# Nine of eleven double turns of a gate/up stage computed as seven products of half sums

## The chip, the cores and the metric

One NeuronCore of one Trainium2 chip runs the whole program. The time is the device time of one execution in microseconds (us); three runs are given by their median. A profile is one further execution with the hardware profiler on; spans and durations in the rows come from it.

## What is computed

Two transformer blocks of depth 2 run one after the other on 512 tokens of width 1024. The change touches only feed-forwards of the second block, which has two in each of its two layers:

```python
def swiglu(x, w_gu, w_down):
    g, u = jnp.split(x @ w_gu, 2, axis=-1)
    return (jax.nn.silu(g) * u) @ w_down

def second_block(x, ffn1_w_gu, ffn1_w_down, ...):
    for l in range(DEPTH):
        x = layer_norm(ALPHA * x + 0.5 * swiglu(x, ffn1_w_gu[l], ffn1_w_down[l]), ln1_g[l], ln1_b[l])
        x = layer_norm(ALPHA * x + hybrid_mixer(x, w_in[l], ...), ln2_g[l], ln2_b[l])
        x = layer_norm(ALPHA * x + 0.5 * swiglu(x, ffn2_w_gu[l], ffn2_w_down[l]), ln3_g[l], ln3_b[l])
```

The hidden width is 2816, so `x @ w_gu` gives 22 tiles of 128 gate columns and 22 tiles of 128 up columns, each a sum over 1024 inputs. All data are float32.

## The kernel before

**Products.** Every matrix product is float32 made of three reduced-precision products. A value is split into a high part of type fp32r and a low part (value minus high part): weights into `w_hi` and `w_lo`, activations into `h_hi` and `h_lo`. `three` issues high by high (L1847), low activation by high weight (L1848) and high activation by low weight (L1849) into one PSUM bank. The weights are the stationary side (a 128x128 block each, one weight load for every matmul), the 512 tokens the moving side.

**Chunks.** The weights come as a stream of chunks of 128x1024 floats (8 stationary blocks, 512 KB). SyncE (SP) loads chunk after chunk into the two halves of `raw` (L526), when the low part of the chunk that stood there is done. ScalarE (ACT) copies `raw` to `w_hi` (`split_hi`, L542) when TensorE (PE) has used the chunk of two before; VectorE (DVE) subtracts it from `raw` into `w_lo` (`split_lo`, L1121). One chunk is 24 matmuls on PE: 8 blocks by 3 products. Two slots of `w_hi` and `w_lo` thus run behind PE's use of them, slot by slot.

**Gate/up.** `gate_up` works in turns. A turn is one hidden tile: a gate chunk and an up chunk, 48 matmuls of 512 columns. Two turns make a double turn, which alternates between banks `ps0`, `ps1` and `ps2`, `ps3` (`ps3` is the tile `sc`); eleven double turns make a stage. ACT takes silu of the gate bank into `stg` (L601), DVE multiplies by the up bank (L1169), ACT makes `hid_hi` (L603) and DVE `hid_lo` (L1175). The first turn of a stage is special (its layer norm is folded in). `down` follows, with `hid_hi` and `hid_lo` as the moving side and eight banks as its outputs; its first pair of chunks needs no hidden tile beyond the first two.

**x.** The residual `x` (16 KB in each partition) lies in SBUF during the stage and is needed again when `down` ends. In the first block it is parked in DRAM once and read back. GpSimd (POOL) has no work in a gate/up stage.

Order is set by hand: each engine has its list, and semaphores tie the lists. `f` numbers the six feed-forwards; f=3, 4 and 5 are the last three.

## Time and profile before

| what | value |
|---|---|
| median of 3 runs | 3521.88 us (3521.74 to 3522.15) |
| profiled execution, span of its instructions | 3520.6 us |
| PE busy | 3484.5 us, 99% |
| DVE busy | 1960.7 us, 56% |
| ACT busy | 1381.0 us, 39% |
| mean DMA rate | 89 GB/s |

The span of the profiled execution lies 1.3 us under the median of the runs. "Busy" of PE counts overlapping matmuls once, so 99% says that some matmul was under way nearly always, not how many columns went through.

### The profile page before, as it was taken

To read this page: it belongs to the slowest core of one execution; us is meant where nothing else is said; L and a number is where in the kernel's file an instruction comes from. 1 tells how busy PE (TensorE), PEld (TensorE's weight loads), DVE (VectorE), ACT (ScalarE), POOL (GpSimd) and SP (SyncE) were. 2 spreads that over 40 slices of the span, in tenths; PEclk is the share of its full clock that TensorE was granted. 3 is DMA by queue.
4 is the path that set the end of the run, shared out by engine and by line. 5 is a ranking of instruction groups with operands and counts; after the bars stand their busy time and mean duration, and the time that the engine had idled before them with its cause. 6 is when DMAs were issued, how large, how long until landed. Compare 5 with 4: busy or idle time off the path is not lost.

```text
span 3520.6 us, 44495 instructions
## 1 busy us (share of the span) xinstructions
PE 3484.5 (99%) x15956; PEld 2801.7 (80%) x15956; DVE 1960.7 (56%) x2532; ACT 1381.0 (39%) x1951; POOL 465.3 (13%) x321
## 2 busy tenths in 40 slices
PE   9999999999999999999999999999999999999998
PEld 6777888888777788888888876788878887678886
DVE  8888544425888644433543588533263327973324
ACT  5555433323555443323332366423243224662223
POOL 3333010001333110002100211100020003030002
...
GB/s 123 60 66 69 108 94 99 98 96 114 72 61 66 96 96 95 98 99 98 101 95 96 90 72 61 90 95 95 96 90 95 95 96 90 49 78 96 96 98 99
DMA packets 88241, 315.01 MB, mean 89 GB/s; under 512 B 10048, under 2 KB 10560, under 8 KB 87872
## 3 DMA queue, kind: packets, MB, share of 16 engines
...
## 4 chain that ended last, share of the span: by engine, by line
PE 83%; DVE 11%; DVEq 3%; ACT 2%; issue 1%; DMA 0%; SPq 0%; ACTq 0%
PE ps L1847 21%; PE ps L1848 20%; PE ps L1849 20%; PE sc L1847 5%; PE sc L1848 5%; PE sc L1849 5%; DVE w_lo L1121 3%; DVE cc_out L1703 2%; PE ps L2023 1%; DVE h_lo L1601 1%; ACT w_hi L542 1%; PE sc L2095 1%; DVEq L1459 1%; DVEq L1625 1%; PE ps L1946 0%
## 5 line engine op out<-in xcount | busy, mean ns | idle before, releaser
L1121 DVE TENSOR_TENSOR w_lo<-raw,w_hi 128x1024 fp32r<-128x1024 f32 x573 | 739.0, 1290 | 1110.4 <-ACT w_hi L542 1109.9
L542 ACT ACTIVATE w_hi<-raw 128x1024 fp32r<-128x1024 f32 x573 | 606.7, 1059 | 1412.8 <-PE ps L1849 757.2
L1847 PE MATMUL ps<-h_hi,w_hi 128*128 128x512 f32 x2576 | 1043.6, 405 | 9.3 <-DVE w_lo L1121 4.4
L1849 PE MATMUL ps<-h_hi,w_lo 128*128 128x512 f32 x2576 | 1005.4, 390 | 0.0
L1848 PE MATMUL ps<-h_lo,w_hi 128*128 128x512 f32 x2576 | 1004.4, 390 | 0.0
L1847 PEld LDWEIGHTS ps<-h_hi,w_hi 128*128 128x128 f32 x2576 | 484.5, 188 | 139.8 <-issue 40.1
L1849 PEld LDWEIGHTS ps<-h_hi,w_lo 128*128 128x128 f32 x2576 | 483.8, 188 | 103.2
L1848 PEld LDWEIGHTS ps<-h_lo,w_hi 128*128 128x128 f32 x2576 | 485.1, 188 | 92.7 <-issue 4.8
L1847 PE MATMUL ps<-hid_hi,w_hi 128*128 (+1 forms) x792 | 309.7, 391 | 0.0
L1849 PE MATMUL ps<-hid_hi,w_lo 128*128 (+1 forms) x792 | 308.2, 389 | 0.0
L1848 PE MATMUL ps<-hid_lo,w_hi 128*128 (+1 forms) x792 | 308.2, 389 | 0.0
L1019 POOL TENSOR_TENSOR squared<-squared,squared 128x512 f32<-128x512 f32 x66 | 117.4, 1778 | 1021.9 <-ACT squared L562 1017.6
L1847 PE MATMUL sc<-h_hi,w_hi 128*128 128x512 f32 x560 | 218.6, 390 | 1.5 <-DVE w_lo L1121 1.5
L1849 PE MATMUL sc<-h_hi,w_lo 128*128 128x512 f32 x560 | 217.9, 389 | 0.0
L1848 PE MATMUL sc<-h_lo,w_hi 128*128 128x512 f32 x560 | 217.9, 389 | 0.0
L1080 POOL TENSOR_TENSOR sq<-x 128x512 f32<-128x512 f32 x6 | 7.7, 1292 | 1346.4 <-DVE x L1673 1263.8
L1847 PEld LDWEIGHTS ps<-hid_hi,w_hi 128*128 128x128 f32 x792 | 148.7, 188 | 31.8 <-issue 1.0
L1848 PEld LDWEIGHTS ps<-hid_lo,w_hi 128*128 128x128 f32 x792 | 148.7, 188 | 31.5 <-issue 1.0
L1849 PEld LDWEIGHTS ps<-hid_hi,w_lo 128*128 128x128 f32 x792 | 148.7, 188 | 31.1
L1175 DVE TENSOR_TENSOR hid_lo<-stg,hid_hi 128x512 f32 (+1 forms) x132 | 91.6, 694 | 120.2 <-ACT hid_hi L603 120.2
L603 ACT ACTIVATE hid_hi<-stg 128x512 f32 (+1 forms) x132 | 83.5, 632 | 161.0 <-DVE stg L1169 156.4
L1847 PEld LDWEIGHTS sc<-h_hi,w_hi 128*128 128x128 f32 x560 | 105.1, 188 | 25.4 <-DVE w_lo L1121 3.6
...
## 6 DMA issues: line engine op xcount, KB each, us to landing
raw<-wts SPq DMA_DIRECT2D x573, 512.0 KB, 3.3
x<-xT ACTq DMA_DIRECT2D x1, 2048.0 KB, 7.9
parked<-x ACTq DMA_DIRECT2D x8, 256.0 KB, 2.0
x<-parked ACTq DMA_DIRECT2D x1, 2048.0 KB, 8.1
outT<-x SPq DMA_DIRECT2D x8, 256.0 KB, 2.1
x<-xT SPq DMA_DIRECT2D x5, 256.0 KB, 7.5
x<-xT ACTq DMA_DIRECT2D x3, 256.0 KB, 4.7
raw<-wts SPq DMA_DIRECT2D x2, 256.0 KB, 5.2
```

Of the source, the lines that this page charges most:

```text
L542: act(w_hi[:, s].rearrange("p a b -> p (a b)"), raw[:, s, :], ACT.Copy).then_inc(s_whi, 1)
L603: act(row(hid_hi, j * 2 + t), stg[t][:], ACT.Copy).then_inc(s_hidh, 1)
L1019: last = eng.tensor_tensor(squared[0][:], squared[0][:], squared[i][:], ALU.add)
L1121: tt(w_lo[:, s].rearrange("p a b -> p (a b)"), raw[:, s, :], w_hi[:, s].rearrange("p a b -> p (a b)").bitcast(F32), ALU.subtract).then_inc ...
L1175: tt(row(hid_lo, j * 2 + t), stg[t][:], row(hid_hi, j * 2 + t).bitcast(F32), ALU.subtract).then_inc(s_hidl, 1)
L1459: eng.drain()
L1601: stt(h_lo[:, k, :], x[:, k, :], par(par2, L, C2_G[i] + k), h_hi[:, k, :].bitcast(F32), ALU.mult, ALU.subtract).then_inc(s_flo, 1)
L1625: eng.drain()
L1703: last = stt(y, shifted, w, y, ALU.mult, ALU.add)
L1847: mm(out, w_hi[:, s, b, :], hi, start=start, stop=False, skip_group_check=True)
L1848: mm(out, w_hi[:, s, b, :], lo, start=False, stop=False, skip_group_check=True)
L1849: return mm(out, w_lo[:, s, b, :], hi, start=False, stop=stop, skip_group_check=True)
```

## The change

For f=3, 4 and 5 (`QUAD_FFNS`) the first two double turns stay as they are. Each of the other nine takes its four chunks (two gate, two up tiles) as a 2x2 block matrix: rows are the two halves of the inputs, columns gate and up, each entry 128x(2x512). The tokens are split into two halves of 256. The 2x2 block product is formed by seven products (Winograd's form of Strassen's scheme) where the plain way takes eight. A product is one stationary chunk (24 matmuls, now with 256 moving columns) with one half-width set of activations. Its blocks are called b to b+6 here.

- Four weight sums per double turn ("quad"): S1 and S3 are made in the region of `x` by two transfers each: SP loads one entry (A21), then a DMA issued by POOL adds another to it (`accum_op`). S2 and S4 are made by DVE in `raw`.
- Activation sums N1, N3, T2, N4 are made once for each stage by DVE and split into high and low parts, beside the plain turns.
- `x` is parked in DRAM after the layer norm ahead of the stage, its place holds S1, S3 and a third slot of weights (`w_hi2`, `w_lo2`), and it is read back at the end of the stage; DVE waits for that.
- The seven products go to `ps0`, `ps1` and `ps2`; intermediate results are combined by DVE (TAKE_V, TAKE_W, TAKE_C22, TAKE_C21, TAKE_C12) and one copy by ACT (C1).
- The nine quads are written out, not looped. Two semaphores of constants are merged elsewhere (`s_ones` into `s_eps`).

```diff
+QUAD_FFNS = (3, 4, 5)
+PLAIN_TURNS = 2
+QUADS = FT // 2 - PLAIN_TURNS
+PRODUCTS = 7
...
+        w2_hi = place("w_hi2", [P, CHUNK, P], F32R, at=x_base)
+        w2_lo = place("w_lo2", [P, CHUNK, P], F32R, at=x_base + 4 * KB)
+        S1, S3 = in_x("S1", 4), in_x("S3", 6)
+        A22 = tmp("A22", 14, 2)
...
+        def quad_w(B):
+            slot = (0, 2, 1)[B % 3]
+            return (w_hi[:, slot], w_lo[:, slot]) if slot < 2 else (w2_hi[:], w2_lo[:])
...
+            def load_quads(e, c0):
+                for q in range(QUADS):
+                    a11, a12, a22, a21 = (a_wts[c0 + 4 * q + i] for i in range(4))
+                    before = PRODUCTS * (q - 1)
+                    if q:
+                        eng.wait_ge(e_lo, lo_done(e, before + 2))
+                        eng.dma_start(S1[:], a21).then_inc(e_s1, 16)
+                        eng.wait_ge(e_lo, lo_done(e, before + 3))
+                        eng.dma_start(S3[:], a21).then_inc(e_s3, 16)
+                        eng.wait_ge(e_sum, s4_done(e, q - 1))
+                        eng.dma_start(raw[:, 0, :], a11).then_inc(s_raw[0], 16)
+                        eng.wait_ge(e_lo, lo_done(e, before + 5))
+                        eng.dma_start(A22[:], a22).then_inc(e_a22, 16)
...
+                eng.wait_ge(e_sum, s4_done(e, QUADS - 1))
+                eng.sem_inc(s_raw[0], 16 * QUADS)
+                eng.dma_start(raw[:, 0, :], a_wts[c1]).then_inc(s_raw[0], 16)
+                eng.wait_ge(e_lo, lo_done(e, BLOCKS - 1))
+                eng.sem_inc(s_raw[1], 16 * QUADS)
+                eng.dma_start(raw[:, 1, :], a_wts[c1 + 1]).then_inc(s_raw[1], 16)
...
+                act(N1_hi, N1[:], ACT.Copy).then_inc(e_hi, 1)
+                for q in range(QUADS):
+                    b = PRODUCTS * q
+                    eng.wait_ge(e_acc1, loads_done(e, q))
+                    if q:
+                        eng.wait_ge(e_used, used(e, b - 1))
+                    block_hi(b + 2, S1[:])
+                    if q:
+                        second_silu(q - 1)
...
+                    eng.wait_ge(s_raw[1], 16 * (pair0 + 2 * PLAIN_TURNS + q + 1))
+                    eng.wait_ge(e_used, used(e, b + 1))
+                    block_hi(b + 4, raw[:, 1, :])
+                    if q:
+                        hidden_hi(q - 1)
...
+                        eng.wait_ge(e_used, used(e, b + 5))
+                        s2_hi(q + 1)
+                    else:
+                        eng.wait_ge(e_used, used(e, b + 6))
+                        split_hi(pair0 + FT, 1)
+                eng.dma_start(x[:], a_parked).then_inc(s_park, 16)
+                second_silu(QUADS - 1)
+                hidden_hi(QUADS - 1)
...
+            def sum_quads(e):
+                c0 = (quad_pairs()[e] + 2 * PLAIN_TURNS) * 2
+                for q in range(QUADS):
+                    eng.wait_ge(e_s1, loads_done(e, q))
+                    eng.dma_start(S1[:], a_wts[c0 + 4 * q + 2], accum_op=ALU.add).then_inc(e_acc1, 16)
+                    eng.wait_ge(e_s3, loads_done(e, q))
+                    eng.dma_start(S3[:], a_wts[c0 + 4 * q], accum_op=ALU.add).then_inc(e_acc3, 16)
...
+                block_lo(0, raw[:, 0, :])
+                s2(0)
+                block_lo(1, raw[:, 0, :])
+                last_plain_turn()
+                eng.drain()
+                eng.sem_inc(s_wlo, N_QUAD)
+                eng.sem_inc(s_pair, N_QUAD // 2)
+                eng.sem_inc(s_hidf, N_QUAD // 2)
+                for q in range(QUADS):
+                    b = PRODUCTS * q
+                    if q:
+                        c12(q - 1)
+                    block_lo(b + 2, S1[:])
+                    if q:
+                        second_product(q - 1)
+                    else:
+                        eng.wait_ge(e_hi, n1_hi_done(e))
+                        tt(N1_lo, N1[:], N1_hi.bitcast(F32), ALU.subtract).then_inc(e_lo, 1)
+                    block_lo(b + 3, S3[:])
+                    eng.wait_ge(e_used, used(e, b + 1))
+                    eng.wait_ge(e_act, act_done(e, q, C1))
+                    if q:
+                        eng.wait_ge(e_ev, ev_done(e, q - 1, TIMES1))
+                    tt(up_s1, halves(ps[1]), up_s0, ALU.subtract).then_inc(e_ev, 1)
+                    block_lo(b + 4, raw[:, 1, :])
+                    eng.wait_ge(e_lo, lo_done(e, b + 4))
+                    tt(raw[:, 1, :], raw[:, 0, :], raw[:, 1, :], ALU.add).then_inc(e_sum, 1)
+                    if q:
+                        hidden_lo(q - 1)
+                    eng.wait_ge(e_used, used(e, b + 2))
+                    eng.wait_ge(s_hidl, f * FT + 2 * (PLAIN_TURNS + q))
+                    tt(gate_s1, halves(ps[2]), up_s0, ALU.add).then_inc(e_ev, 1)
+                    block_lo(b + 5, A22[:])
+                    eng.wait_ge(e_used, used(e, b + 3))
+                    eng.wait_ge(e_ev, ev_done(e, q, TAKE_W))
+                    tt(gate_s1, halves(ps[1]), gate_s1, ALU.subtract).then_inc(e_ev, 1)
+                    block_lo(b + 6, raw[:, 1, :])
+                    if q < QUADS - 1:
+                        block_lo(b + 7, raw[:, 0, :])
+                        s2(q + 1)
+                    else:
+                        split_lo(pair0 + FT, 0)
+                    eng.wait_ge(e_used, used(e, b + 5))
+                    tt(up_s0, halves(ps[1]), up_s0, ALU.subtract).then_inc(e_ev, 1)
+                    if q < QUADS - 1:
+                        block_lo(b + 8, raw[:, 0, :])
+                    eng.wait_ge(e_act, act_done(e, q, SILU0))
+                    eng.wait_ge(e_ev, ev_done(e, q, TAKE_C21))
+                    tt(gate_s0, gate_s0, up_s0, ALU.mult).then_inc(e_ev, 1)
+                c12(QUADS - 1)
+                split_lo(pair0 + FT, 1)
+                second_product(QUADS - 1)
+                hidden_lo(QUADS - 1)
+                eng.wait_ge(s_park, x_moved(e, 1))
...
+            def seven(e, f):
+                def product(b, bank, hi, lo, fresh):
+                    wh, wl = quad_w(b)
+                    eng.wait_ge(e_lo, lo_done(e, b))
+                    for t in range(2):
+                        out = bank[:, t * HALF:(t + 1) * HALF]
+                        for k in range(CHUNK // 2):
+                            i = t * (CHUNK // 2) + k
+                            mm(out, wh[:, i, :], hi[:, k, :], start=fresh and i == 0, stop=False, skip_group_check=True)
+                            mm(out, wh[:, i, :], lo[:, k, :], start=False, stop=False, skip_group_check=True)
+                            last = mm(out, wl[:, i, :], hi[:, k, :], start=False, stop=i == CHUNK - 1, skip_group_check=True)
+                    last.then_inc(e_used, 1)
+                for q in range(QUADS):
+                    b = PRODUCTS * q
+                    if q:
+                        eng.wait_ge(e_act, act_done(e, q - 1, SILU0))
+                    else:
+                        eng.wait_ge(s_pair, f * FT + 2 * PLAIN_TURNS + 1)
+                    product(b, ps[0], h_hi[:, 0:4, 0:HALF], h_lo[:, 0:4, 0:HALF], True)
+                    if q:
+                        eng.wait_ge(e_ev, ev_done(e, q - 1, TAKE_C21))
+                    product(b + 1, ps[1], T2_hi[:], T2_lo[:], True)
+                    if q:
+                        eng.wait_ge(e_ev, ev_done(e, q - 1, TAKE_C12))
+                    else:
+                        eng.wait_ge(s_pair, f * FT + 2 * PLAIN_TURNS + 2)
+                        eng.wait_ge(e_lo, n1_lo_done(e))
+                    product(b + 2, ps[2], N1_hi, N1_lo, True)
+                    eng.wait_ge(e_ev, ev_done(e, q, TAKE_V))
+                    product(b + 3, ps[1], N3_hi[:], N3_lo[:], False)
+                    eng.wait_ge(e_act, act_done(e, q, C1))
+                    product(b + 4, ps[0], h_hi[:, 4:8, 0:HALF], h_lo[:, 4:8, 0:HALF], False)
+                    eng.wait_ge(e_ev, ev_done(e, q, TAKE_C22))
+                    product(b + 5, ps[1], N4_hi[:], N4_lo[:], False)
+                    product(b + 6, ps[2], h_hi[:, 4:8, HALF:], h_lo[:, 4:8, HALF:], False)
```

On DVE, before: the body of the loop over double turns, first turn (`stg0` is the silu of the gate, `ps1` the up bank).

```order
L1121 TENSOR_TENSOR w_lo_54<-raw_52,w_hi_53 128x1024
L1120 REGISTER_ALU
L1121 TENSOR_TENSOR w_lo_54<-raw_52,w_hi_53 128x1024
L1156 ISA
L1164 REGISTER_ALU
L1169 TENSOR_TENSOR stg0_82<-stg0_82,ps1 128x512
L1175 ISA
L1175 TENSOR_TENSOR hid_lo_57<-stg0_82,hid_hi_56 128x512
```

On DVE, now: from the last plain turn into the first quad (`w_lo2` is the third slot, L1520 the low part of N1, L1527 is TAKE_V).

```order
L1480 TENSOR_TENSOR w_lo_54<-raw_52,w_hi_53 128x1024
L1485 TENSOR_TENSOR raw_52<-raw_52,S1_111 128x1024
L1480 TENSOR_TENSOR w_lo2_110<-raw_52,w_hi2_109 128x1024
L1442 TENSOR_TENSOR stg1_83<-stg1_83,sc 128x512
L1448 TENSOR_TENSOR hid_lo_57<-stg1_83,hid_hi_56 128x512
L1480 TENSOR_TENSOR w_lo_54<-S1_111,w_hi_53 128x1024
L1520 TENSOR_TENSOR h_lo_51<-N1_123,h_hi_50 128x4x256
L1480 TENSOR_TENSOR w_lo_54<-S3_112,w_hi_53 128x1024
L1527 TENSOR_TENSOR ups_125<-ps1,ups_125 128x2x256
```

And on DVE inside a quad, from TAKE_V of the second one to TAKE_C22, the longest stretch between two results that PE waits for (L1530 is S4, L1536 TAKE_W, L1541 TAKE_C22).

```order
L1527 TENSOR_TENSOR ups<-ps,ups 128x2x256
L1480 TENSOR_TENSOR w_lo<-raw,w_hi 128x1024
L1530 TENSOR_TENSOR raw<-raw 128x1024
L1498 TENSOR_TENSOR hid_lo<-gates,hid_hi 128x1024
L1536 TENSOR_TENSOR gates<-ps,ups 128x2x256
L1480 TENSOR_TENSOR w_lo<-A_113,w_hi 128x1024
L1541 TENSOR_TENSOR gates<-ps,gates 128x2x256
```

Where DVE had two `w_lo` and two 512-wide operations for each turn, a quad has seven `w_lo`, three more operations of 1024 elements and seven of 512.

On SP, before: the loop that loads two chunks.

```order
L526 ISA
L526 DMA raw<-wts 128x1024
L525 REGISTER_ALU
L526 ISA
L526 DMA raw<-wts 128x1024
L522 REGISTER_ALU
L522 COMPARE_AND_BRANCH
```

On SP, now: one quad's five loads (A21 twice, A11, A22, A12).

```order
L647 DMA S_111<-wts 128x1024
L649 DMA S_112<-wts 128x1024
L651 DMA raw<-wts 128x1024
L653 DMA A_113<-wts 128x1024
L655 DMA raw<-wts 128x1024
```

POOL, behind its last operation of the layer norm ahead of the stage, now issues two adding DMAs for each quad.

```order
L1357 TENSOR_TENSOR x<-x,mu 128x512 x6
L1364 DMA S_111<-wts 128x1024
L1366 DMA S_112<-wts 128x1024
```

Four loads of a double turn have become five loads and two adding transfers, of 512 KB each.

## Rows read from the trace of the kernel before

**Rows 1.** The page: span and part 1, busy us and instructions.

```profile
span 3520.6 us, 44495 instructions
PE 3484.5 (99%) x15956; PEld 2801.7 (80%) x15956; DVE 1960.7 (56%) x2532; ACT 1381.0 (39%) x1951; POOL 465.3 (13%) x321
```

**Rows 2.** The page, part 4: the chain of work that ended last.

```profile
PE 83%; DVE 11%; DVEq 3%; ACT 2%; issue 1%; DMA 0%; SPq 0%; ACTq 0%
```

**Rows 3.** Windows, busy us of each engine: twenty turns of the last gate/up.

```profile
3169.92:3387.59 217.67, 217.67 (x962) 180.31 (x961) 74.83 (x80) 64.78 (x80) 0.00 (x0) 1.00 0.29 96
```

**Rows 4.** Timeline of ACT, last gate/up: start us, us, operation.

```profile
3169.92 0.63 ACT L603 ACTIVATE hid_hi<-stg 128x512 fp32r<-128x512 f32 x1 [1.41 <-DVE stg L1169]
3172.37 1.06 ACT L542 ACTIVATE w_hi<-raw 128x1024 fp32r<-128x1024 f32 x1 [1.82 <-PE ps L1849]
3177.81 1.06 ACT L542 ACTIVATE w_hi<-raw 128x1024 fp32r<-128x1024 f32 x1 [4.38 <-PE ps L1849]
3178.78 0.58 ACT L601 ACTIVATE stg<-ps 128x512 f32<-128x512 f32 x1
...
3387.59 0.63 ACT L603 ACTIVATE hid_hi<-stg 128x512 f32 x1 [1.52 <-DVE stg L1169]
```

**Rows 5.** Timeline of PE in the same stage, one matmul a row.

```profile
3170.81 0.39 PE L1847 MATMUL ps<-h_hi,w_hi 128*128 128x512 f32 x1
3171.04 0.39 PE L1848 MATMUL ps<-h_lo,w_hi 128*128 128x512 f32 x1
3171.27 0.39 PE L1849 MATMUL ps<-h_hi,w_lo 128*128 128x512 f32 x1
3171.49 0.39 PE L1847 MATMUL ps<-h_hi,w_hi 128*128 128x512 f32 x1
```

**Rows 6.** Timeline of PE in the first block: eight matmuls of 128 columns.

```profile
1162.14 0.39 PE L1849 MATMUL ps<-h_hi,w_lo 128*128 128x512 f32 x1
1162.37 1.05 PE L2023 MATMUL ps<-X,Y 128*128 128x128 f32 x8
1163.17 0.48 PE L1847 MATMUL ps<-h_hi,w_hi 128*128 128x512 f32 x1
```

**Rows 7.** Groups by shape: busy us, mean ns of one, idle before.

```profile
L2023 PE MATMUL ps<-X,Y 128*128 128x128 f32 x448 | 59.3, 275 | 0.4 <-DVE X L1469 0.4
```

**Rows 8.** Timeline of weight loads around matmuls of 4 and 2 columns.

```profile
2213.99 0.19 PEld L2183 LDWEIGHTS ps<-gain_and_bias,w_hi 128*128 128x128 f32 x1
2214.22 0.19 PEld L2185 LDWEIGHTS ps<-gain_and_bias,w_lo 128*128 128x128 f32 x1
2214.33 0.19 PEld L1847 LDWEIGHTS ps<-h_hi,w_hi 128*128 128x128 f32 x1
2214.44 0.19 PEld L1848 LDWEIGHTS ps<-h_lo,w_hi 128*128 128x128 f32 x1
2214.67 0.19 PEld L1849 LDWEIGHTS ps<-h_hi,w_lo 128*128 128x128 f32 x1
```

**Rows 9.** Timeline of DVE: operations that follow each other without a wait.

```profile
3153.62 0.68 DVE L1187 TENSOR_TENSOR h_lo<-x,h_hi 128x512 fp32r<-128x512 f32 x1
3154.22 0.68 DVE L1659 TENSOR_TENSOR x<-x,sc 128x512 f32<-128x512 f32 x1
...
3178.91 1.23 DVE L1121 TENSOR_TENSOR w_lo<-raw,w_hi 128x1024 fp32r<-128x1024 f32 x1 [4.21 <-ACT w_hi L542]
3180.05 0.68 DVE L1169 TENSOR_TENSOR stg<-stg,ps 128x512 f32<-128x512 f32 x1
```

**Rows 10.** DMA view, 3200 to 3380 us: queue (packets, MB, share of 16 engines), issues.

```profile
q1 hardware_dynamic: 4752, 17.30, 28.8%
raw<-wts SPq DMA_DIRECT2D x33, 512.0 KB, 3.2
```

**Rows 11.** The page, part 6: transfers of `x`, KB each, us to landing.

```profile
parked<-x ACTq DMA_DIRECT2D x8, 256.0 KB, 2.0
x<-parked ACTq DMA_DIRECT2D x1, 2048.0 KB, 8.1
```

**Rows 12.** Waits, 3170 to 3386 us: us in total, times, longest.

```profile
DVE w_lo L1121 <- ACT w_hi L542: 124.4, 40, 4.2
ACT w_hi L542 <- PE ps L1849: 79.0, 30, 4.4
```

More of the change, by code:

```diff
@@ L478, in layer2, with quad_pairs, hi_done, lo_done @@
             return gu1, down1, w_in, w_out, gu2, gu2 + N_GU // 2
+        def quad_pairs():
+            return layer2(0)[4], layer2(1)[0], layer2(1)[4]
+        def quad_w(B):
+            slot = (0, 2, 1)[B % 3]
+            return (w_hi[:, slot], w_lo[:, slot]) if slot < 2 else (w2_hi[:], w2_lo[:])
+        def hi_done(e, b):
+            return e * (BLOCKS + 4) + b + (5 if b >= 2 else 4)
+        def lo_done(e, b):
+            return e * (BLOCKS + 4) + b + (5 if b >= 3 else 4)
+        def token_done(e, i):
+            return e * (BLOCKS + 4) + i + 1
+        def n1_hi_done(e):
+            return e * (BLOCKS + 4) + 6
+        def n1_lo_done(e):
+            return e * (BLOCKS + 4) + 7
+        def token_sums_done(e, n):
+            return e * (2 * QUADS + 4) + n
+        def s2_done(e, q):
+            return token_sums_done(e, 4) + 2 * q + 1
+        def s4_done(e, q):
+            return s2_done(e, q) + 1
+        def used(e, b):
+            return e * BLOCKS + b + 1
+        def act_done(e, q, step):
+            return 3 * (e * QUADS + q) + step
+        def ev_done(e, q, step):
+            return 7 * (e * QUADS + q) + step
+        def loads_done(e, q):
+            return 16 * (e * QUADS + q + 1)
+        def x_moved(e, back):
+            return 16 * (KT + 2 * e + 1 + back)
+        C1, SILU0, SILU1 = 1, 2, 3
+        TAKE_V, TAKE_W, TAKE_C22, TAKE_C21, TIMES0, TAKE_C12, TIMES1 = range(1, 8)
+        def flat(w):
+            return w.rearrange("p a b -> p (a b)")
+        def halves(bank):
+            return cube(bank[:], HALF)
         def projected(L, h, tile):
@@ L521, in _, with load_pairs @@
             eng.dma_start(par2[:], a_par2).then_inc(s_const, 16)
-            with eng.Fori(2, DEPTH * (CH1 + CH2) // 2 + 1) as pair:
-                for s in range(2):
-                    src = a_wts[bass.ds(eng.snap(pair * 2 + s), 1)].rearrange("a p n -> p (a n)")
-                    eng.wait_ge(s_wlo, pair * 2 + s + 1)
-                    eng.dma_start(raw[:, s, :], src).then_inc(s_raw[s], 16)
+            def load_pairs(lo, hi):
+                with eng.Fori(lo, hi) as pair:
+                    for s in range(2):
+                        src = a_wts[bass.ds(eng.snap(pair * 2 + s), 1)].rearrange("a p n -> p (a n)")
+                        eng.wait_ge(s_wlo, pair * 2 + s + 1)
+                        eng.dma_start(raw[:, s, :], src).then_inc(s_raw[s], 16)
@@ L527, in _ @@
+            start = 2
+            for e, gu in enumerate(quad_pairs()):
+                load_pairs(start, gu + 2 * PLAIN_TURNS)
+                load_quads(e, (gu + 2 * PLAIN_TURNS) * 2)
+                start = gu + N_GU // 2 + 1
+            load_pairs(start, DEPTH * (CH1 + CH2) // 2 + 1)
             for j, k in enumerate(DOWN_ORDER):
@@ L853, in _, with layer_norm @@
             eng.dma_start(sin2[:], a_c2[:, 3 * P + SEQ:3 * P + 2 * SEQ]).then_inc(s_const2, 16)
-            def layer_norm(i, L, c0, order):
+            def layer_norm(i, L, c0, order, park=False):
                 n = 3 * L + i
@@ L1910, in gate_up @@
                     turn(0, 1)
-                with eng.Fori(1, FT // 2) as j:
-                    turn(j, 0)
-                    turn(j, 1)
+                if f in QUAD_FFNS:
+                    turn(1, 0)
+                    turn(1, 1)
+                    seven(QUAD_FFNS.index(f), f)
+                else:
+                    with eng.Fori(1, FT // 2) as j:
+                        turn(j, 0)
+                        turn(j, 1)
             def down(pair0, f, centre=None):
@@ L1923, in turn @@
                         for n in DOWN_ORDER:
+                            if first and s == 0 and n == 0 and f in QUAD_FFNS:
+                                e = QUAD_FFNS.index(f)
+                                eng.wait_ge(e_act, act_done(e, QUADS - 1, SILU0))
+                                eng.wait_ge(e_ev, ev_done(e, QUADS - 1, TAKE_C12))
                             if first and s == 0 and n == 2:
```

193 lines of the change are left out of this document (173 added, 20 removed).

## The prediction, made before the run

> **What bounds the kernel now.** I read the page first. PE is busy 3484.5 of 3520.6 us [rows 1], and 83% of the chain that ended last is PE, 11% DVE [rows 2]. But busy time does not say how fast matmuls follow one another, so the next view is the stage itself. Twenty turns of the last gate/up take 217.67 us, and PE is busy in all of it, DVE in 74.83 and ACT in 64.78 us [rows 3]; its ends are the first and the last `hid_hi` of the stretch [rows 4]. A turn is therefore 217.67 / 20 = 10.88 us, a double turn 21.77 us. A turn has 48 matmuls, so one takes a step of 10.88 / 48 = 0.2267 us; the starts on the timeline stand 0.22 to 0.23 us apart, while each row lasts 0.39 us, because matmuls overlap [rows 5]. The waits show that nobody else matters: DVE waits 124.4 us for `w_hi`, and `w_hi` waits 79.0 us for PE [rows 12]. PE's step sets this stage, and the stage is exactly what the change edits.
>
> **PE's part.** Before: nine double turns x 96 matmuls x 0.2267 = 195.9 us in each of three stages, 587.6 us. Now: nine quads x 7 products x 24 = 1512 matmuls in each stage, of 256 columns. The change pays only if the step of a 256-column matmul is under 21.77 / 168 = 0.1296 us. No row shows a 256-column matmul of this type, so I bound the step:
>
> - From below: eight 128-column matmuls in float32 occupy 1.05 us [rows 6] with 0.275 us for one [rows 7], so their step is (1.05 - 0.275) / 7 = 0.111 us, although they are half as wide. Weight loads around matmuls of 4 and 2 columns start 0.11 us apart [rows 8]: that is what one weight load takes, and every new matmul still has one. So 0.111.
> - In proportion to the width: 0.2267 / 2 = 0.1133.
> - From above: 512 columns at 2.4 GHz (the granted clock of the stretch is 1.00 [rows 3]) are 0.2133 us, which leaves 0.0134 us in a step. If that is a fixed price of each matmul, the new step is 0.1067 + 0.0134 = 0.120.
> - Further off, a step that does not shrink at all (0.2267) is excluded by the 0.111 of rows 6 and 7, where load and matmul do overlap.
>
> I take 0.115: the proportional value and a little for a stream and a load (0.11) that are now almost equally long, which the eight narrow matmuls showed at 0.111 at worst. A product is 24 x 0.115 = 2.76 us, a quad 19.32, nine quads 173.9 us: 22.0 us less than before in each stage.
>
> Here the row comes first: the step for 512 columns is 0.2267 us. The Trainium skill, "TensorE: Matmul & The Clock Gate", section "Back-to-back issue gap", gives N / 2.4 GHz and 2.5 ns for a warm matmul: 0.216 us for 512 columns, which the trace does not bear out, and 0.109 for 256. By it a quad would be 18.3 us and three stages would gain 93 us of PE time where my sum has 66. By the same page, section "LDWEIGHTS", a load of 128 columns takes 107 ns, with which rows 8 agree; that keeps the step from being less.
>
> **DVE and ACT in a quad.** On DVE a `w_lo` is followed by the next operation after 3180.05 - 3178.91 = 1.14 us, a 512-wide one after 0.60 us [rows 9]. A quad has ten operations of 1024 elements (seven `w_lo`, S2, S4, `hid_lo`) and seven of 512: 10 x 1.14 + 7 x 0.60 = 15.6 us of 19.3. ACT: seven `w_hi` and a `hid_hi` of 1024 at about 0.97 (3178.78 - 3177.81, [rows 4]) and three of 512 at 0.58 is 9.5 us. Both fit. Their order has to fit too. The tightest place is TAKE_C22, for which product b+5 waits. Counting from the start of a quad, TAKE_V is free at 2 x 2.76 = 5.5 (product b+1 done). ACT's `w_hi` for b+4 starts then too and ends at 6.8; then w_lo, S4, `hid_lo`, TAKE_W, w_lo, TAKE_C22 are 4 x 1.14 + 2 x 0.60 = 5.8, so 12.6 to 12.8. Product b+5 starts at 5 x 2.76 = 13.8: 1 us of cover. Every `w_lo` is ready about 2.6 us after its slot is free, and needed 5.5 us after. So steady quads cost nothing beyond PE; were that 1 us gone, the excess would be paid 27 times.
>
> **The transfers.** The adding DMA is nowhere in the trace. What it may take follows from a ring: S2 (1.2) - ACT `w_hi` of b+1 (1.06) - `w_lo` (1.23) - second factor and TAKE_C12 (0.6 + 0.6) - `w_lo` of b+2, which frees S1 (1.23) - load of A21 (3.2 [rows 10]) - adding DMA - next S2. Without the last, 9.1 us, and some 0.3 for hand-overs. The ring must not exceed 19.3, so the adding DMA may take 9.9 us from issue to landing; at 12.4 the quad is back at 21.8. Nearest rows: a plain load of the same 512 KB lands in 3.2 us [rows 10], 2 MB into the same memory in 8.1 [rows 11]. From below it is a plain load; from above nothing bounds it but the engines. Engine time: 33 chunks took 28.8% of 180 us, 1.57 us each [rows 10]. A quad has five loads (7.9 us) and two adding ones, which have room for 5.7 us of all sixteen engines each, 3.6 times a load. I take it between one and two loads (3.2 to 6.4 us), hidden. The Trainium skill, "DMA: Bandwidth & Descriptors", section on the SWDGE path, states 2.0 us and bytes at 436 GB/s for a transfer issued by GpSimd, which would be 3.2 us for 512 KB; no row here shows one.
>
> **Ends of the stage.** (a) Start: product b+2 of the first quad waits for the low part of N1. On ACT and DVE this comes behind the last plain turn: S2's `w_hi` and `w_lo` put the multiplication at about +0.8 us after PE's last plain matmul; then 0.7, `hid_hi` 0.63, N1's high part 1.06, `w_hi` 1.06, `w_lo` 1.23, N1's low part 1.23, with hand-overs about 7.3 us. The product is due at 5.5: 1.8 us of PE idle, 0 to 3. (b) End: DVE waits for `x` to be back. It is issued 1.2 us after the last product and lands 8.1 us later [rows 11], at 9.3; the next `w_lo` (1.23) is ready at 10.6, and PE has two chunks of `down` ready, 10.88 us. Covered by 0.3 us; if weight loads share the engines it is late by up to one load's 1.57. I take 0.7. (c) Token sums: seven more operations on DVE (8 us) in two double turns in which DVE is a third busy, and parking `x`, 8 us of transfers while raw loads have 5 us of slack: 0.3 at most. Together 2.8 us a stage, from 0.5 to 5.
>
> **Sum.** 3 x (22.0 - 2.8) = 57.6 us off the profiled 3520.6, so a span of 3463.0; with the 1.3 us by which the median stands above it, 3464.3 us. At a step of 0.120 a quad is 20.16 and the gain 3 x (14.5 - 2.8) = 35 us: 3487. At 0.111: 3 x (28.1 - 2.8) = 76 us: 3446.
>
> **The rivals.**
>
> 1. *PE at the weight load's pace.* The step falls to the 0.111 of a load: 3446. For it: loads start 0.11 apart [rows 8]. Against: 512 columns pay 6% over the clock already [rows 5]. By the 0.109 of the Trainium skill, "TensorE: Matmul & The Clock Gate", it would be 3437.
> 2. *The ring of transfers is the bound, in part.* An adding DMA of 11 us makes a quad 20.4, gain 3 x (12.3 - 2.8) = 28 us: 3493. For it: an adding transfer has to read what it writes. Against: it would need over three times a load's 3.2 us [rows 10].
> 3. *Slower: the same ring far beyond its limit.* The adding DMA decides from 12.4 us, less the ends' 2.8 / 9 = 0.3, so 12.1. At 14 us a quad is 23.4 us: 9 x 1.6 + 2.8 = 17.5 us a stage lost, 3574. Place: DVE waits for S1 in front of S2, and everything behind it on DVE with it.
> 4. *The narrow matmul does not pay.* A step at 0.130 or more, if load and stream disturb one another at equal length: nothing gained from the quads and 8 us lost at the ends, 3530. Against: rows 6 and 7.
>
> **Chances.** My forecast (step 0.112 to 0.121, transfers hidden) 0.66; rival 1 0.12; rival 2 0.10; rival 3 0.05; rival 4 0.04; what remains, 0.03, is no change. A change under 0.2%, about 7 us, can hardly be told in this kernel. Faster 0.88, same 0.03, slower 0.09. The range 3444 to 3500 reaches over the bounds of the step, most of rival 2 and the slow end of the ends.
>
> **What would show it.** A new row for 256-column matmuls with starts 0.115 apart; a quad of 19.3 us in steps of seven products without PE idle; DVE busy about 80% there; the adding DMA landing in 3 to 7 us and no wait of DVE S2 for it; about 1.8 us idle ahead of the first product on N1; `down` starting without a gap. I would be wrong if the step is over 0.12, or if S2, C22 or `x` show as releasers of PE's waits.

## The result, and the profile after

| | before | after |
|---|---|---|
| median of the runs | 3521.75 us (3521.55 to 3522.15, 5 runs) | 3509.18 us (3505.92 to 3514.02, 5 runs) |
| profiled execution, span | 3520.6 us | 3507.2 us |

The ratio is 0.9964, 95% interval 0.9951 to 0.9976: faster by 12.6 us, where 57.6 were forecast, and outside the range of 3444 to 3500 us. The gain of this profiled execution is 13.4 us, so it misses the forecast span of 3463.0 us by 44.2 us.

The page after, span and part 1, as [rows 1], and the engines of the chain that ended last, as [rows 2]:

```profile
span 3507.2 us, 47879 instructions
PE 3450.1 (98%) x17900; PEld 2863.3 (82%) x17900; DVE 2220.3 (63%) x2799; ACT 1482.0 (42%) x2044; POOL 511.3 (15%) x375
...
PE 74%; DVE 13%; DMA 4%; ACT 3%; DVEq 3%; issue 2%; SPq 0%; ACTq 0%
```

PE is 3450.1 us busy in a span of 3507.2: 57.1 us without a matmul where [rows 1] have 36.1. DMA stood at 0% of the chain in [rows 2] and has 4% now, about 140 us: transfers have come to lie on the path, the resource that rival 2 named.

**The step.** Timeline of PE in a quad, one 256-column matmul a row (start, us), which answers to [rows 5]:

```profile
3299.64 0.28 PE L2287 MATMUL ps<-h_hi,w_lo 128*128 128x256 f32 x1
3299.76 0.28 PE L2285 MATMUL ps<-h_hi,w_hi 128*128 128x256 f32 x1
```

Starts stand 0.12 us apart, not 0.115. Undisturbed, a quad of 168 takes 20.11 us (0.1197 a matmul).

**The first quad.** It starts at 3178.89 and the second at 3204.26: 25.37 us instead of 20.11. In f=3 and f=4 it is 27.20 and 26.89. Timeline of PE with the waits that the view shows:

```profile
3178.89 0.28 PE L2285 MATMUL ps<-h_hi,w_hi 128*128 128x256 f32 x1
...
3181.64 0.28 PE L2287 MATMUL ps<-h_hi,w_lo 128*128 128x256 f32 x1
3183.94 0.58 PE L2285 MATMUL ps<-T_hi,w_hi 128*128 128x256 f32 x1 [2.02 <-DVE w_lo L1480]
...
3185.39 0.41 PE L2285 MATMUL ps<-T_hi,w_hi 128*128 128x256 f32 x1
3185.60 0.41 PE L2286 MATMUL ps<-T_lo,w_hi 128*128 128x256 f32 x1
...
3189.84 0.36 PE L2285 MATMUL ps<-h_hi,w_hi 128*128 128x256 f32 x1 [1.33 <-DVE h_lo L1520]
...
3204.26 0.28 PE L2285 MATMUL ps<-h_hi,w_hi 128*128 128x256 f32 x1
```

PE waits at product b+1 (T2) for its weights, and at product b+2 for the low part of N1 (L1520). Only the second wait was forecast. Between them the steps are 0.21 us, and the granted clock of that stretch is 0.51, the lower of its two levels (1.2 GHz), behind the idle time (windows, us of each engine busy, then PEclk, DMA share, GB/s):

```profile
3183.90:3187.30 3.40, 3.36 (x16) 3.37 (x17) 1.27 (x2) 2.59 (x4) 0.00 (x0) 0.51 0.00 0
```

What the weights waited for stands in the chain that ended last (start, us, what), in the last two plain turns:

```profile
3164.91 1.23 DVE N L1459
3166.13 1.15 DVE w_lo L1394
3167.30 0.34 SPq L658
3167.74 6.47 DMA S<-wts
3174.21 0.29 issue
3174.50 5.79 DMA S<-wts
3180.31 1.23 DVE raw L1485
3181.57 1.06 ACT w_hi L784
3182.66 0.51 DVE w_lo L1480
```

The first A21 load goes out at 3167.74, behind N4 (its bytes are read by the token sums until then) and behind a load of `raw` on SP's queue. It lands 6.47 us later, the adding DMA lands 5.79 us after its issue, and S2 (L1485) starts at 3180.31, 1.4 us after PE has begun the quads. DVE stood 4.34 us in front of S2.

**The later quads.** They take 20.11 to 21.21 us. Over the 24 later quads of the three stages 13.5 us lie above 20.11 each: 9.1 are waits of at most 0.8 us at product b+1, 2.9 are waits at product b, and the rest are single steps of 0.19 us behind such waits. One of them on SP, POOL, ACT, DVE and PE:

```profile
3235.43 0.33 SPq L651 DMA_DIRECT2D raw<-wts  x1
...
3234.26 0.86 POOL L1364 DMA_DIRECT2D S<-wts  x1 [18.92 <-DMA S<-wts]
3237.12 0.86 POOL L1366 DMA_DIRECT2D S<-wts  x1 [2.00 <-DMA S<-wts]
...
3243.34 1.06 ACT L784 ACTIVATE w_hi<-raw 128x1024 fp32r<-128x1024 f32 x1 [4.84 <-DMA raw<-wts]
...
3245.76 1.23 DVE L1485 TENSOR_TENSOR raw<-raw,S 128x1024 f32<-128x1024 f32 x1
...
3248.17 1.23 DVE L1480 TENSOR_TENSOR w_lo<-raw,w_hi 128x1024 fp32r<-128x1024 f32 x1 [0.59 <-ACT w_hi L784]
...
3249.54 0.36 PE L2285 MATMUL ps<-T_hi,w_hi 128*128 128x256 f32 x1 [0.65 <-DVE w_lo L1480]
```

The load of A11 is issued at 3235.43, between the two adding transfers (3234.26 and 3237.12), and lands 7.9 us later (ACT's `w_hi` starts with it); everything behind it (high part, low part, S2, high part, low part) follows without a pause and is late for PE. The DMA view from 3200 to 3340 us, for [rows 10]:

```profile
q1 hardware_dynamic: 4877, 17.76, 36.7%
q0 software_dynamic: 1841, 6.69, 27.1%
...
S<-wts SPq DMA_DIRECT2D x14, 512.0 KB, 4.1
S<-wts POOLq DMA_DIRECT2D x13, 512.0 KB, 8.9
raw<-wts SPq DMA_DIRECT2D x13, 512.0 KB, 7.9
A<-wts SPq DMA_DIRECT2D x6, 512.0 KB, 8.3
```

A load that landed in 3.2 us now takes 7.9, and an adding transfer 8.9. These medians hold A11's loads together with A12's, and S1's transfers together with S3's.

Taken one by one, the loads of A11 account for the waits at product b+1 in all 24 later quads. In fourteen A11 took 7.1 us or more to land, and PE waits in each of them; in the other ten it took 3.1 to 6.8, and PE waits in none.

**The end.** DVE waits 3.03 us for `x`, but PE goes on without a pause (last quad matmul 3370.75, `down` 3370.87):

```profile
3379.51 1.23 DVE L1394 TENSOR_TENSOR w_lo<-raw,w_hi 128x1024 fp32r<-128x1024 f32 x1 [3.03 <-DMA x<-parked]
...
3370.75 0.28 PE L2287 MATMUL ps<-h_hi,w_lo 128*128 128x256 f32 x1
3370.87 0.40 PE L2225 MATMUL sc<-hid_hi,w_hi 128*128 128x512 f32 x1
```

### The profile page after: what moved, and what is told of

Read it like the earlier page. It is cut to its first block, busy times and chain, and to the rows that moved or that the text cites. A ratio compares the mean times of both kernels' runs of the same rounds, so it can differ in the third digit from the quotient of the medians.

```text
span 3507.2 us, 47879 instructions
## 1 busy us (share of the span) xinstructions
PE 3450.1 (98%) x17900; PEld 2863.3 (82%) x17900; DVE 2220.3 (63%) x2799; ACT 1482.0 (42%) x2044; POOL 511.3 (15%) x375
## 4 chain that ended last, share of the span: by engine, by line
PE 74%; DVE 13%; DMA 4%; ACT 3%; DVEq 3%; issue 2%; SPq 0%; ACTq 0%
PE ps L2225 17%; PE ps L2227 16%; PE ps L2226 16%; PE sc L2225 4%; PE sc L2226 4%; PE sc L2227 4%; DMA raw<-wts 3%; PE ps L2285 3%; PE ps L2287 3%; PE ps L2286 3%; DVE w_lo L1394 2%; DVE cc_out L2081 2%; DVE w_lo L1480 2%; PE ps L2455 1%; ACT w_hi L784 1%
## 5 line engine op out<-in xcount | busy, mean ns | idle before, releaser
L2225 PE MATMUL ps<-h_hi,w_hi 128*128 128x512 f32 x1928 | 792.3, 411 | 7.8 <-DVE w_lo L1394 3.4
L2227 PE MATMUL ps<-h_hi,w_lo 128*128 128x512 f32 x1928 | 753.6, 391 | 0.0
L2226 PE MATMUL ps<-h_lo,w_hi 128*128 128x512 f32 x1928 | 752.6, 390 | 0.0
L2225 PEld LDWEIGHTS ps<-h_hi,w_hi 128*128 128x128 f32 x1928 | 363.0, 188 | 112.1 <-issue 38.6
L2227 PEld LDWEIGHTS ps<-h_hi,w_lo 128*128 128x128 f32 x1928 | 362.4, 188 | 78.8
L2226 PEld LDWEIGHTS ps<-h_lo,w_hi 128*128 128x128 f32 x1928 | 363.8, 189 | 67.6 <-issue 4.8
L2285 PE MATMUL ps<-h_hi,w_hi 128*128 128x256 f32 x864 | 245.2, 284 | 5.9 <-DVE h_lo L1520 4.1
L2286 PE MATMUL ps<-h_lo,w_hi 128*128 128x256 f32 x864 | 244.4, 283 | 0.0
L2287 PE MATMUL ps<-h_hi,w_lo 128*128 128x256 f32 x864 | 244.2, 283 | 0.0
L2285 PEld LDWEIGHTS ps<-h_hi,w_hi 128*128 128x128 f32 x864 | 165.2, 191 | 7.8 <-issue 6.2
L2286 PEld LDWEIGHTS ps<-h_lo,w_hi 128*128 128x128 f32 x864 | 165.4, 191 | 0.1
```

Of the source, the lines that this page charges most:

```text
L2225: mm(out, w_hi[:, s, b, :], hi, start=start, stop=False, skip_group_check=True)
L2226: mm(out, w_hi[:, s, b, :], lo, start=False, stop=False, skip_group_check=True)
L2227: return mm(out, w_lo[:, s, b, :], hi, start=False, stop=stop, skip_group_check=True)
L2285: mm(out, wh[:, i, :], hi[:, k, :], start=fresh and i == 0, stop=False, skip_group_check=True)
L2286: mm(out, wh[:, i, :], lo[:, k, :], start=False, stop=False, skip_group_check=True)
L2287: last = mm(out, wl[:, i, :], hi[:, k, :], start=False, stop=i == CHUNK - 1, skip_group_check=True)
```

## The experiments

In all of them "first quads" are the three of f=3, 4 and 5, from the first matmul of a quad to the first of the next, and "later quads" are the other 24. Ratios are to the kernel before; quads are read from the profiled execution, in e3, e4 and e9 the slowest of its run.

**e1_widths.** The kernel before, with its gate/up matmuls cut along the tokens: f=3 into 2 x 256 columns, f=4 into 4 x 128, f=5 into 384 + 128.

```diff
+                cuts = {3: (0, 256, 512), 4: (0, 128, 256, 384, 512), 5: (0, 384, 512)}.get(f)
...
+                    for k in range(CHUNK):
+                        for a, z in zip(cuts, cuts[1:]):
+                            last = three(out[:, a:z], s, k, h_hi[:, k, a:z], h_lo[:, k, a:z],
+                                         k == 0 and a == 0, k == CHUNK - 1)
```

> The kernel before, with only the gate/up turns of the last three feed-forwards cut into narrower matmuls: 512 columns as 2 x 256 (f=3), 4 x 128 (f=4), 384 + 128 (f=5); same result, no half sums. If the price beyond the columns is fixed at 0.0134 us for each matmul: a step of 0.120 at 256 and 0.173 at 384 columns, and 0.11 at 128, where the weight load (0.11) is the floor. A turn of f=3 is then 96 x 0.120 = 11.5 us. If it is proportional to the width: 0.1133 at 256, 0.170 at 384, and a turn of f=3 stays at 10.9 us. If 0.120 in the changed kernel comes from its other traffic (adding transfers, more DVE work, half sums), the plain kernel shows 0.113 at 256.

Measured (3804.4 us, one run), PE at 256, 128 and 384 columns, and weight loads among the 128-column matmuls:

```profile
2299.75 0.28 PE L1849 MATMUL ps<-h_hi,w_lo 128*128 128x256 f32 x1
2299.87 0.28 PE L1847 MATMUL ps<-h_hi,w_hi 128*128 128x256 f32 x1
...
2699.82 0.27 PE L1848 MATMUL sc<-h_lo,w_hi 128*128 128x128 f32 x1
2699.93 0.28 PE L1849 MATMUL sc<-h_hi,w_lo 128*128 128x128 f32 x1
...
3399.73 0.34 PE L1848 MATMUL ps<-h_lo,w_hi 128*128 128x384 f32 x1
3399.91 0.34 PE L1849 MATMUL ps<-h_hi,w_lo 128*128 128x384 f32 x1
...
2749.90 0.19 PEld L1847 LDWEIGHTS ps<-h_hi,w_hi 128*128 128x128 f32 x1
2750.01 0.19 PEld L1848 LDWEIGHTS ps<-h_lo,w_hi 128*128 128x128 f32 x1
```

The step is 0.120 at 256 columns, 0.17 to 0.18 at 384 and 0.11 at 128, where weight loads follow one another at the same 0.11. The 256 and 384 values are columns / 2.4 GHz and about 0.0134 us. (In f=5 384- and 128-column matmuls alternate three by three: the first wide step behind narrow ones is 0.23 and the first narrow one 0.06, and together they make about what 0.174 and 0.11 would.) So the price is a fixed one for each matmul from 256 to 512 columns and has nothing to do with the quads; at 128 columns the step is that of the weight loads.

**e2_no_add.** The kernel after without its adding transfers: S1 and S3 are A21 alone, which leaves two of the four weight sums out.

```diff
-                    eng.dma_start(S1[:], a_wts[c0 + 4 * q + 2], accum_op=ALU.add).then_inc(e_acc1, 16)
+                    eng.sem_inc(e_acc1, 16)
...
-                    eng.dma_start(S3[:], a_wts[c0 + 4 * q], accum_op=ALU.add).then_inc(e_acc3, 16)
+                    eng.sem_inc(e_acc3, 16)
```

> The changed kernel without its adding transfers: POOL passes the semaphore on when A21 has landed, so S1 and S3 hold A21 alone and the output is not the reference's. Theory: the transfers are too slow together. At the start S2 waits for S1 (load 6.5 us, adding 5.8 us), and in steady quads ACT waits for the load of A11, which takes 7 us beside the adding ones where a lone load takes 3.2. Then the first quads lose 5 us each, their clock drop goes, steady quads are all at 7 x 24 x 0.120 = 20.1 us, and the kernel gains 3 x (5 + 3) = 25 us: 3484. Rival: the stalls come from the order of work on DVE and ACT; then first quads stay at 25 to 27 us, 20.1 and 21.0 alternate as before, and the time stays at 3505 to 3510.

Measured 3480.51 us (3480.32 to 3481.01), ratio 0.9884 (0.9868 to 0.9899). First quads 21.14 us, all others 20.11; loads land in 3.2 to 3.3 us. So all that the kernel after loses beyond the step, but 1.0 us a stage at N1's low part, comes with POOL's transfers. Whether it is their adding or their number, this run does not say (see e7).

**e3_early.** On DVE T2 and N4 ahead of the second plain turn's multiplication instead of behind that turn's work, and the first A21 load ahead of the `raw` load on SP.

```diff
+                    tt(T2[:], x[:, 4:8, HALF:], N1[:], ALU.add).then_inc(e_sum, 1)
+                    tt(N4[:], x[:, 4:8, 0:HALF], T2[:], ALU.subtract).then_inc(e_sum, 1)
+                    turn(0, 1, ())
...
+                        eng.dma_start(S1[:], a21).then_inc(e_s1, 16)
                         eng.wait_ge(s_wlo, c0 + 1)
                         eng.dma_start(raw[:, 0, :], a11).then_inc(s_raw[0], 16)
-                        eng.dma_start(S1[:], a21).then_inc(e_s1, 16)
```

> The changed kernel with its start alone moved: DVE makes T2 and N4 right behind N1 and N3, ahead of the second turn's multiplication, and SP issues the first A21 (for S1) before the first A11. Theory: S1 is loaded about 4 us earlier, PE's wait for the second product (4.0, 3.8 and 2.3 us between two starts) and the half clock behind it (1.4 us) go, the wait at the third product (1.7 us) shrinks to about 1: some 4.5 to 6 us a stage, 13 to 18 in all, 3493. Rival: the start is held by the plain turn's own work on DVE and ACT; then at most 1 us a stage, 3506 to 3510. Steady quads are not touched by either.

Measured 3494.59 us (3491.18 to 3497.78), ratio 0.9921 (0.9907 to 0.9934). First quads 21.29, 21.30 and 22.36 us; the others still 20.1 to 22.2. The start can be mended by order alone, and is about half of the loss. The edit moves DVE's sums and SP's load together and does not part them.

**e4_s3_by_dve.** S3's sum by DVE; one adding transfer in a quad.

```diff
-                    eng.dma_start(S3[:], a_wts[c0 + 4 * q], accum_op=ALU.add).then_inc(e_acc3, 16)
...
+                    tt(S3[:], raw[:, 0, :], S3[:], ALU.add).then_inc(e_acc3, 1)
```

> The changed kernel with S3 summed by DVE (one more operation of 1024 elements in each quad, placed where DVE waits for ACT) and so with one adding transfer a quad, not two. Theory (transfer time is what steady quads lack): A11 lands earlier, the 0.9 us waits at the second product go, 3 us a stage, about 9 in all: 3500, with less spread than the 8 us of the changed kernel. Rival (DVE has no room for 1.2 us more, since the ring through S2 is DVE's and ACT's): quads of 21 us throughout, 3515 to 3530.

Measured 3498.66 us (3497.91 to 3504.37), ratio 0.9937 (0.9923 to 0.995). First quads 29.35, 27.27 and 26.65 us. Of the 24 later ones 17 take 20.11, the others up to 21.40. Most of the steady waits go with the second adding transfer, but not all; the start gets worse by 0.4 to 2.2 us (here S3's sum of the first quad stands on DVE ahead of A11's low part).

**e5_both** is e3 and e4 together, with S3's sum of the first quad behind A11's low part; **e6_best** is e5 with N1's split ahead of the last hidden tile on ACT and DVE.

```diff
+                act(N1_hi, N1[:], ACT.Copy).then_inc(e_hi, 1)
+                eng.wait_ge(s_hidf, f * FT + 4)
+                act(hid_hi[:, 3, :], stg[1][:], ACT.Copy).then_inc(s_hidh, 1)
```

> The early start of e3 and S3 by DVE of e4 together (in the first quad S3 is summed behind the low part of A11, not ahead of it). If the two losses are separate, the gains add: e3 took 14.6 us off the changed kernel, e4 10.5; e4's first quads were 1 to 2 us worse than the changed kernel's, which goes here. So 3509.2 - 14.6 - 10.5 = 3484, with first quads of 21.3 us and nearly all others at 20.1; the kernel without adding transfers (3480.5) is the floor. Rival (both took the same slack): 3491 to 3495.

> e5 with N1's split moved: ACT makes N1's high part ahead of the last plain turn's hid_hi, DVE its low part right behind that turn's multiplication. Theory: the third product's wait of 1.1 us in each first quad (21.3 instead of 20.1 in e3) goes: 3 us less than e5, 3481. Rival: it moves to the next product of the first quad (C1 or S3 late), and the time equals e5's.

Measured: e5 3486.45 us (3485.32 to 3487.54), ratio 0.9899 (0.9883 to 0.9916), first quads 22.1 to 22.4; e6 3483.44 us (3483.3 to 3485.43), ratio 0.9892 (0.9875 to 0.9908), first quads 20.39, 21.44 and 21.63. By the medians N1's place is worth 3 us over the three stages; the two ranges just overlap. e5's 3484 was missed by 2.5 us: its first quads were expected at 21.3.

**e7_plain_pool.** POOL issues the same transfers without adding (S1 and S3 hold a plain weight block, so two sums are left out): is it the queue or the adding?

```diff
-                    eng.dma_start(S1[:], a_wts[c0 + 4 * q + 2], accum_op=ALU.add).then_inc(e_acc1, 16)
+                    eng.dma_start(S1[:], a_wts[c0 + 4 * q + 2]).then_inc(e_acc1, 16)
```

> The changed kernel with POOL's two transfers as plain loads into the same places: same bytes, same queue and waits, nothing added (so S1 holds A22, S3 holds A11, and the output is not the reference's). It tells whether adding is dear or two more transfers are. If adding is (3.1 us of all sixteen engines for 512 KB where a load takes 1.55): the share of POOL's queue halves, they land in 4 to 5 us, A11 in 5, steady quads are 20.1 us, the start loses 2 instead of 4 us: 3490. If seven transfers a quad are too many whatever they do: steady quads like the changed kernel's, 20.1 to 21.0, and about 3505.

Measured 3494.88 us (3490.82 to 3497.01), ratio 0.9922 (0.9905 to 0.9938): 20 of the 24 later quads 20.11, the others up to 20.53; first quads 25.2 to 25.5, a loss of over 5 us where 2 were expected. So the start loses nearly as much with plain transfers, in f=3 and f=4 mostly at product b+2 (2.8 us). DMA view, 3200 to 3340 us:

```profile
q0 software_dynamic: 2016, 7.34, 16.4%
...
S<-wts POOLq DMA_DIRECT2D x14, 512.0 KB, 5.2
raw<-wts SPq DMA_DIRECT2D x14, 512.0 KB, 5.1
```

14 transfers took 16.4% of 140 us, 1.64 us of all sixteen engines each, like a load. In the kernel after the adding ones, 6.69 MB or 12.8 of them, took 27.1%: 3.0 us each (3.2 in e4, by the same division). An adding transfer costs about twice a load's engine time.

**e8_a11_first.** One exchange on SP: in every quad but the first, A11's load goes out ahead of the second A21 load, so that S3's adding transfer comes later. Both adding transfers are kept.

```diff
-                        eng.wait_ge(e_lo, lo_done(e, before + 3))
-                        eng.dma_start(S3[:], a21).then_inc(e_s3, 16)
                         eng.wait_ge(e_sum, s4_done(e, q - 1))
                         eng.dma_start(raw[:, 0, :], a11).then_inc(s_raw[0], 16)
+                        eng.dma_start(S3[:], a21).then_inc(e_s3, 16)
```

> The changed kernel with one pair of SP's loads exchanged in every quad but the first: A11 (into raw) is issued ahead of the second A21 (into S3), which so starts 3 us later. All transfers stay. If A11 is late because of its place behind other loads, it lands 1.5 us earlier, and the waits of 0.9 us go: 4 us a stage, 3497. If it is late because the adding transfers and loads share sixteen engines (the share of the engines is 0.61 over the quads), the exchange moves the delay to S3's chain or leaves A11 at 6 to 8 us: 3503 to 3512.

Measured 3494.7 us (3491.55 to 3497.84), ratio 0.9923 (0.9908 to 0.9938). Every steady quad takes 20.11 us; the first ones 27.45, 25.49 and 25.73. DMA view of the same stretch, and the windows of 3206 to 3366 us of after and of e8:

```profile
S<-wts POOLq DMA_DIRECT2D x14, 512.0 KB, 6.2
raw<-wts SPq DMA_DIRECT2D x14, 512.0 KB, 4.2
```

```profile
3206.00:3366.00 160.00, 156.50 (x1291) 154.79 (x1291) 123.98 (x132) 75.10 (x85) 12.09 (x14) 1.00 0.61 165
```

```profile
3206.00:3366.00 160.00, 160.00 (x1296) 158.11 (x1296) 123.92 (x130) 77.40 (x85) 11.25 (x13) 1.00 0.66 181
```

The engines are busier (share 0.66 against 0.61), and PE is busy in all 160 us. What set the waits was not the engines' total load but which transfers shared them with A11's load. In all 24 later quads A11 landed in 3.3 to 5.7 us.

**e9_spaced.** e6, with the second A21 load of the first quad only after S1's adding transfer has landed.

```diff
+                        eng.wait_ge(e_acc1, loads_done(e, 0))
                         eng.dma_start(S3[:], a21).then_inc(e_s3, 16)
```

> e6 with the first quad's second A21 load issued only when S1's adding transfer has landed. In e6 the first quads are 20.4, 21.4 and 21.6 us, a quad being 20.1. If what is left there is the adding transfer sharing the engines (9.5 us in e3 beside two loads, where it takes 5 to 6 beside none), S1 lands 3 us earlier and the first quads are 20.1 to 20.4: 3481. Rival: S3 is late instead, nothing gained: 3483 to 3486.

Measured 3493.39 us (3491.8 to 3500.2), ratio 0.992 (0.9906 to 0.9933), 10 us worse than e6. First quads 22.3 to 23.8, and many later ones at 21 or more. Neither expectation held. In 13 of the 14 later quads that wait at product b+1, A11 took 7.3 us or more to land; in the quads without a wait it took 7.0 or less. That the late start makes A11's loads late is not shown.

**e10_start_and_order** joins e3, N1's place from e6 and e8's exchange; **e11_all** is e6 with e8's exchange (S3 by DVE).

> Three moves of order, both adding transfers kept in every quad: T2 and N4 and the first A21 load ahead of the second plain turn; N1's split ahead of the hidden tile; and in all later quads A11's load ahead of the second A21 load. My theory (the waits at the start come from the lateness of S1, the 0.9 us waits of later quads from A11's place behind S3's load, and the two add up): first quads 20.4 to 22.5 us, all other quads 20.11, 3482 us, 3480 to 3485. Rival (two adding transfers at the start delay each other and S3, so the sum on VectorE is needed as well): first quads 23 or more, 3487 to 3492.

> The same with S3's sum on VectorE, one adding transfer in a quad: e6_best with A11's load ahead of S3's. My theory: e6's later quads still lose a little to A11's place, about 2 us in all, so 3481.5 us, 3480.5 to 3483. Rival (what is left in e6 lies in its first quads alone): 3483.4, the same as e6. With S3's sum on VectorE the A21 load for S3 comes later here, so a third way is S3 late and 3485 or more.

Measured: e10 3477.32 us (3476.38 to 3478.07), ratio 0.9873 (0.9856 to 0.9889), 31.9 us under the kernel after, and the fastest of all; e11 3484.22 us (3481.85 to 3485.21), ratio 0.989 (0.9874 to 0.9907). In e10 every quad, the first ones too, takes 20.10 to 20.16 us, and no later load of A11 takes over 6.7 us. Its page and chain:

```profile
span 3475.3 us, 47882 instructions
PE 3438.6 (99%) x17900; PEld 2856.3 (82%) x17900; DVE 2223.3 (64%) x2799; ACT 1484.6 (43%) x2044; POOL 512.9 (15%) x375
...
PE 84%; DVE 10%; DVEq 3%; ACT 2%; issue 1%; DMA 0%; SPq 0%; ACTq 0%
```

DMA has left the chain. PE's passage into the quads and S2 of the first one:

```profile
3157.72 0.39 PE L2236 MATMUL sc<-h_hi,w_lo 128*128 128x512 f32 x1
3157.95 0.28 PE L2294 MATMUL ps<-h_hi,w_hi 128*128 128x256 f32 x1
...
3155.84 1.23 DVE L1489 TENSOR_TENSOR raw<-raw,S 128x1024 f32<-128x1024 f32 x1 [0.81 <-DMA S<-wts]
```

S2 starts 2.1 us ahead of the first product, where it started 1.4 us behind it. e10 is 5 us better than I expected, and outside my 3480 to 3485: I had taken over e3's first quads, which still had N1's wait and the bunched transfers of the stage. In e11 DVE waits 19.4 us in eight quads of f=3 for S3's load, up to 3.7 us (L1506 is the sum S3), the mechanism of the third way of its expectation, though the time is e6's and under that way's 3485:

```profile
DVE S L1506 <- DMA S<-wts: 19.4, 8, 3.7
```

## Why the prediction missed, by its own steps

The miss is 44.2 us of span. By its terms (us, three stages):

| term | predicted | measured in after | share of the miss |
|---|---|---|---|
| nine quads of PE, each | 19.32 | 20.11 | 27 x 0.79 = 21.3 |
| start, over the three first quads | 5.4 | 7.1 + 6.8 + 5.3 = 19.1 | 13.7 |
| steady quads beyond PE's step | 0 | 13.5 | 13.5 |
| end, token sums, parking | 3.0 | 0 | -3.0 |

They make 45.5. The other 1.3 us lie outside the quads, where the kernel after is that much shorter than before; I can't say why. The steady part is the time from the first to the last matmul of the quads (191.30, 192.05 and 191.86 us) less e10's (180.83, 180.83, 180.89) and the starts. From the other side, e10 has the first row alone and lies 12.3 us over the forecast: 21.3, less the 8.4 of ends that it doesn't pay, is 12.9.

1. **The step of 256 columns: mis-sized, 0.115 for 0.120.** The mechanism was right, and the true value was the upper bound of the three. What failed is "I take 0.115: the proportional value and a little". The 0.0134 us over the clock in [rows 5] were a row of this very kind of matmul, while the reasons for 0.115 came from 128-column ones, which run at the load's pace (e1). The bound should have been the forecast: alone it makes 3487. The Trainium skill, "TensorE: Matmul & The Clock Gate", section "Back-to-back issue gap", gives N / 2.4 GHz and 2.5 ns as the gap of a single warm matmul, so 0.109 for 256 columns; the trace does not agree (0.120). The Trainium skill, same page, section "LDWEIGHTS", gives a weight load of P columns P / 1.2 ns, by which 128 columns are an estimated 107 ns; the 0.11 of e1 agrees.
2. **The start: "(a) 1.8 us of PE idle".** The named wait is there (1.56 to 1.78 us between starts in place of 0.12; 1.0 us of it stays in e2, where nothing else delays the quad). A second stood ahead of it that the sum did not have: S1's load and adding transfer. I placed S2's `w_hi` and `w_lo` "at about +0.8 us after PE's last plain matmul" and never asked when S1 was there. The order on SP and the token sums left it no slack, and the landing times did the rest. From the issue of S1's load to S2 it was 14.4, 14.1 and 12.6 us in the three stages. At the forecast's own prices (3.2 for the load, at most 6.4 for the adding transfer, 0.3 between them) it would have been 9.9: 4.5, 4.2 and 2.7 us sooner, more than the 4.0, 3.7 and 2.2 us that PE waited at product b+1. By that estimate the missing term alone would have cost nothing; with the landing times of step 4 it cost the wait. Behind the wait the granted clock stood at half for 3.4 us, about 16 steps of 0.213 for 0.120, 1.5 us. e3 moved only this start and took 14.6 us off.
3. **"So steady quads cost nothing beyond PE": wrong, and not at the place I called the tightest.** TAKE_C22 never made PE wait. The ring through S1 was taken as the one at risk, and it held: it allows 13.9 us for load and adding transfer in a quad of 20.11 (20.1 less the 6.2 of its other links), and they took 9.3 to 13.1 in the later quads, with a median of 11.2. S2 waited once for S1 there, 1.2 us, and PE lost nothing by it. The chain that was late is not in the prediction: S4, load of A11, `w_hi`, `w_lo`, S2, `w_hi`, `w_lo`. The only price for a load is 3.2 us [rows 10]; in the quad shown this one took 7.9. The 24 later quads part at about 7 us, as told above, and e8 shows it: there it lands in 3.3 to 5.7 and the waits are gone, with both adding transfers kept. Of the signs that the prediction named against itself, one came true: PE's waits were for a `w_lo` made from S2.
4. **The adding transfer: "between one and two loads (3.2 to 6.4 us), hidden".** Its engine time is two loads (e7), within the bound, and well under the 5.7 us of room. Its landing was 8.9, outside the 3 to 7 us that it was to show; the engines were shared, and the plain transfer of e7, half as dear, landed in 5.2. Engine time and landing time are different prices, and I let the first stand for the second. An estimate from the Trainium skill, "DMA: Bandwidth & Descriptors", section on the SWDGE path (2.0 us and the bytes at 436 GB/s), is 3.2 us for 512 KB. The traces do not agree with it: 5.2 for a plain one of POOL (e7) and 5.79 for the adding one in the chain, though both ran beside other transfers.
5. **DVE and ACT in a quad: right.** 15.6 us of DVE in 20.11 is 78%, measured 123.98 of 160 (77%); ACT 9.5 in 20.11 is 47%, measured 75.10 of 160.
6. **End, token sums, parking: over-priced.** "Covered by 0.3 us" held, the further 1.0 us a stage did not come.

The rivals: 1 (0.111) and 4 (0.130 or more) are out by e1. Rival 3 did not occur. Rival 2 named the right resource, and its quad of 20.4 us lies near the 20.67 that the 24 later quads take on average, but by luck: the ring through S1, from which it came, did not bind, and its 3493 is 16 us under the measured time.

What stays open: how the engines divide between transfers in flight. Beside A11's load are the two adding transfers (3.0 us of engine time each), its own 1.5 and the two loads behind it (3238.49 and 3240.22 on SP, 1.5 each): 10.5 us in all, so 7.9 us of landing asks for no mechanism beyond sharing, but no run shows the shares. e8 also lets S1's adding transfer start 3.1 us ahead of A11's load instead of 1.2, and did not keep this apart from S3's; e4, which takes only S3's away, removes most of the waits, but leaves some where A11 still took over 7 us. Why A11's load lands in under 7 us in some quads of the kernel after, of e4 and of e9 and not in others stays open, and so does why S3's load makes some quads of e11 wait and not others.
